# A two-layer trunk on one Trainium2 core: weight rings that outlive a stage, and output products inside the last attention turn

## The diff under test

The rings `w_raw` (three slots), `w_hi` and `w_lo`, and the PSUM banks `main` and `E`, are allotted once in `trunk` and shared by all stages; the stages after the delta layer add one slot of their own (`w_more`), so that their rings keep four. Each stage now loads, and in part splits, the first subs of the next. (1) `norm_and_gates` loads seven subs of the delta stage, splits five and multiplies four (`product`: the q and k tiles of pair 0), with one kstep between two of its gate products. (2) The last delta turn loads three subs of the a_ projection and splits the first. (3) The a_ projection loads three of the attention stage, scales and splits the first; the root and the reciprocal behind its sum of squares move to the attention stage, and `gate_sums` moves behind the first sub. (4) The last attention turn gets 48 ksteps: heads 0 to 7 times the weights of six output tiles, added to the stream and stored (`part`); its places are a new table, and `keep_busy` is gone. It loads three subs of the y_ projection and splits the first; that projection has 26 subs in place of 32, finds heads 0 to 7 in `xh` and `xl`, and loads the other eight. (5) In the last delta turn each of the four o slots has its own wait.

```diff
@@ Turn.steps @@
+            if s[0] in self.done and s[1] < self.done[s[0]]:
+                return False
+            if s[0] == "scale" and s[1] >= self.order.subs and self.unscaled:
+                return False
@@ norm_and_gates, PE @@
             for k in range(KT):
                 pe.wait_ge(normed, k + 1)
+                if k:
+                    product(*divmod(k - 1, KSUB))
...
                 m.then_inc(ab_step, 1)
+            product(1, KSUB - 1)
+            for k in range(KSUB):
+                product(2, k)
...
+            for k in range(KSUB):
+                product(3, k)
@@ delta_layer: turns, SP's o loads, the end of the last turn @@
-            body(Turn(order, 0, behind=False))
+            body(Turn(order, 0, behind=False, done=(AHEAD_LOADS, AHEAD_SPLITS, AHEAD_SUBS)))
...
                         if k == 0:
-                            wait(sp, kept.after(turn, 3, ago=1))
-                            wait(sp, silu.after(turn, 3, ago=1))
-                            wait(sp, z_made.after(turn, 5, ago=1))
                             sp.wait_ge(o_out.sem, 16 * min(EARLY_K // 2, PAIRS - 1))
+                        if k < O_SLOTS:
+                            wait(sp, (kept.after(turn, 2, ago=1), kept.after(turn, 3, ago=1), silu.after(turn, 3, ago=1),
+                                      z_made.after(turn, 5, ago=1))[k])
...
+                        if m == EARLY - 1:
+                            dve.wait_ge(hi_made, SUBS * (PAIRS + 1) + 1 - AHEAD_SPLITS)
+                            nc.vector.tensor_tensor(w_lo[:, 0], w_raw[:, 0], w_hi[:, 0].bitcast(F32), ALU.subtract)
@@ attention_layer, turns and PE @@
-            body(Turn(order, FH - 1, split=False))
-            body(Turn(last_order, FH, front=False, before=order))
+            body(Turn(order, FH - 1, unscaled=True))
+            body(Turn(last_order, FH, front=False, before=order, early=True))
...
-                    if not turn.front and what in ("kout", "vout", "score", "turn", "value"):
-                        keep_busy(BUSY_B)
-                    if what == "kstep":
+                    if what == "kstep" and turn.early:
                         n, k = a
+                        if k == 0:
+                            pe.wait_ge(lo_made, SUBS_B * p + n + 1 - NEXT_SPLITS)
+                            wait(pe, raw_made.after(turn, n + 2, ago=1) if n < 2 else part_made.after(turn, n - 2))
+                        if n == 0:
+                            wait(pe, o_lo.after(turn, k))
+                        cols, width = halves(False)
+                        for hi, x in ((w_hi, xh), (w_hi, xl), (w_lo, xh)):
+                            for e, s in enumerate(cols):
+                                m = nc.tensor.matmul(main[2 * (n % 2) + e][:, 0:width], hi[:, n % split_ring, k, :], x[:, k, s],
+                                                     start=(k == 0 and hi is w_hi and x is xh), stop=(k == KSUB - 1 and hi is w_lo))
...
+                        if turn.fixed and p == 0 and (n, k) == (1, 0):
+                            pe.wait_ge(r_rooted, 1)
+                            gate_sums()
@@ LAST_HEAD_PLACES, two of its lines @@
-        "score": [2.01, 20.01, 27.01, 37.01, 46.01],
+        "score": [6.01, 9.02, 10.01, 20.01, 28.01],
+        "osplit": [2.01, 2.02, 2.03, 2.04, 2.05, 2.06, 2.07, 2.08],
```

More of the change, by code:

```diff
@@ L116, with __init__ @@
 class Turn:
-    def __init__(self, order, p, front=True, behind=True, split=True, before=None, early=False):
+    def __init__(self, order, p, front=True, behind=True, split=True, before=None, early=False, done=(0, 0, 0), unscaled=False):
         self.order, self.p, self.front, self.behind, self.split, self.early = order, p, front, behind, split, early
@@ L122, in __init__ @@
         self.fixed = isinstance(p, int)
+        self.unscaled = unscaled
+        self.done = dict(zip(("load", "split", "kstep", "scale"), (*done, done[1])))
     def has(self, kind):
@@ L455, in _ @@
                                  ).then_inc(wab_in, 16)
+            for g in range(RAW_RING):
+                load_w(g)
             sp.wait_ge(took_a, 10)
@@ L458, in _ @@
             sp.dma_start(scratch["h0"].rearrange("k p t -> p k t"), hT[:]).then_inc(stored, 16)
+            for g in range(RAW_RING, AHEAD_LOADS - 1):
+                load_w(g)
             sp.wait_ge(gate_v, 9)
@@ L494, in _, with product @@
                 m.then_inc(summed, 1)
+            def product(n, k):
+                if k == 0:
+                    pe.wait_ge(w_low, n + 1)
+                at = KSUB * (n % 2) + k
+                pe.wait_ge(low, at + 1)
+                for wt, x in ((w_hi, xh), (w_hi, xl), (w_lo, xh)):
+                    for h in range(2):
+                        m = nc.tensor.matmul(banks[2 * (n // 2) + h][:, 0:HALF], wt[:, n % SPLIT_RING, k, :], x[:, at, h * HALF:(h + 1) * HALF],
+                                             start=(at == 0 and wt is w_hi and x is xh), stop=(at == KT - 1 and wt is w_lo))
+                if k == KSUB - 1:
+                    m.then_inc(sub_used, 1)
             pe.wait_ge(took_a, 10)
@@ L1379, in _, with project_back @@
             turns(dve, body)
-def project_back(nc, top, io, keep, tag, plan, o_dram, w, residual, held=0, out=None):
+def project_back(nc, top, io, keep, tag, plan, o_dram, w, residual, held=0, out=None, after=None, loads=0, splits=0):
     raw_ring, split_ring, o_ring = 4, 2, 4
@@ L1468, in _ @@
                 sp.dma_start(res[:, i % 2, used], residual[m][:, used]).then_inc(res_in[i % 2], 16)
+            for g in range(NEXT_LOADS if after else 0):
+                sp.wait_ge(lo_made, max(range(g, len(subs), raw_ring)) + 1 - splits)
+                sp.dma_start(w_raw[g], after[g]).then_inc(next_in, 16)
+            if after:
+                sp.wait_ge(next_in, 16 * NEXT_LOADS)
         @block.tensor
@@ L1533, in _ @@
                     split(g + split_ring)
+                if after and i == len(plan) - 1:
+                    act.wait_ge(next_scaled, 1)
+                    act.wait_ge(sub_used, len(subs) - 1)
+                    nc.scalar.activation(w_hi[:, 0], w_raw[0], ACT.Copy).then_inc(hi_made, 1)
                 act.wait_ge(h_made, i + 1)
@@ L1791, in turns @@
         def turns(engine, body):
-            body(Turn(order, 0, behind=False))
+            body(Turn(order, 0, behind=False, done=(0, NEXT_SPLITS, 0)))
             body(Turn(order, 1))
@@ L1842, in _ @@
             pe.wait_ge(start, 4)
-            def keep_busy(n):
-                for _ in range(n):
-                    nc.tensor.matmul(main[0][:, 0:HALF], w_hi[:, 0, 0, :], xh[:, 0, 0:HALF], start=True, stop=True)
             def gate_sums():
@@ L2092, in _ @@
             act.wait_ge(fo_out.sem, 16 * FH)
+            for i in range(2):
+                act.wait_ge(part_out[i], 16 * len(range(i, EARLY_B, 2)))
         @block.vector
```

327 lines of the change are left out of this document (233 added, 94 removed).

## The computation

```python
# delta layer: 16 pairs of heads; w_in gives q, k, v, z and two gates per head
u = rms_norm(h, norm_g) @ w_in
c = silu(short_conv(qkv, conv_w))                # 4 taps along the tokens
o, s_new = gated_delta_rule(l2(q), l2(k), v, g, beta, s0)
h = h + (rms_norm(o, out_norm_g) * silu(z)) @ w_out
# shared key side, then attention: 16 heads
k, v, logf = split(rms_norm(h, kv_norm_g) @ kv_w)
q, z = split(rms_norm(h, norm_g) @ w_in_b)
h = h + (attention(q, k, v, logf) * silu(z)) @ w_out_b   # meta tokens dropped at the end
```

## Baseline

| what | value |
|---|---|
| median of three runs | 3618.3 us |
| the profiled execution's own time | 3613.48 us |
| its span, first to last instruction | 3611.7 us |
| PE busy | 3461.8 us (96%) |
| DVE busy, ACT busy | 2400.9 us, 1445.9 us |
| mean granted clock of PE | 0.984 of full speed |
| 512 KB weight loads, issue to landing | 4.0 to 4.2 us |

### Its profile

The page is one execution under the profiler, slowest core; times in us unless marked ns, Lnnn a source line. Parts: engine busy times, 40 slices in busy tenths (PEclk is TensorE's granted clock), DMA queues, the critical chain, the costliest instruction groups (busy, mean ns, idle before and its releaser), DMA issues. The chain is left out here.

```text
span 3611.7 us, 65878 instructions
## 1 busy us (share of the span) xinstructions
PE 3461.8 (96%) x26645; PEld 3350.3 (93%) x26645; DVE 2400.9 (66%) x4566; ACT 1445.9 (40%) x2888; POOL 8.0 (0%) x10
## 2 busy tenths in 40 slices
PE   5899999999999999999978999899999999999799
PEld 3899999999999999999978999799999999999799
DVE  4578888888888878878864322376666666666422
ACT  4344454444454444454433222234444434444322
POOL 0000000000000000000000000000000000000000
PEclk9899999999999999999989999999999999999899
DMA  3344423344423344333354444233343343332443
GB/s 114 97 107 108 107 73 88 91 102 108 102 78 88 91 102 108 94 83 91 87 147 134 153 126 127 76 98 107 94 113 99 86 117 94 105 102 73 145 128 97
DMA packets 699491, 373.80 MB, mean 103 GB/s; under 512 B 125107, under 2 KB 667174, under 8 KB 698630
## 3 DMA queue, kind: packets, MB, share of 16 engines
q1 hardware_dynamic: 604726, 293.09, 31.4%
q10 hardware_dynamic: 94464, 76.50, 6.9%
HBM read 309.39 MB, written 60.14 MB: 102 GB/s over the span
## 5 line engine op out<-in xcount | busy, mean ns | idle before, releaser
L878 PE MATMUL main<-xh,w_hi 128*128 128x280 f32 x3264 | 747.1, 310 | 17.4 <-DVE w_lo L1140 10.7
L878 PE MATMUL main<-xh,w_lo 128*128 128x280 f32 x3264 | 688.0, 292 | 0.0
L878 PE MATMUL main<-xl,w_hi 128*128 128x280 f32 x3264 | 686.5, 292 | 0.0
L878 PEld LDWEIGHTS main<-xh,w_hi 128*128 128x128 f32 x3264 | 511.4, 190 | 22.3 <-DVE w_lo L1140 11.7
L878 PEld LDWEIGHTS main<-xh,w_lo 128*128 128x128 f32 x3264 | 520.8, 189 | 0.0
L878 PEld LDWEIGHTS main<-xl,w_hi 128*128 128x128 f32 x3264 | 518.7, 189 | 0.0
L1897 PE MATMUL b_main<-xh,b_w_hi 128*128 128x272 f32 (+1 forms) x2048 | 454.6, 303 | 0.0
L1897 PE MATMUL b_main<-xh,b_w_lo 128*128 128x272 f32 (+1 forms) x2048 | 426.8, 290 | 0.0
L1897 PE MATMUL b_main<-xl,b_w_hi 128*128 128x272 f32 (+1 forms) x2048 | 426.3, 289 | 0.0
L1897 PEld LDWEIGHTS b_main<-xh,b_w_hi 128*128 128x128 f32 x2048 | 322.8, 189 | 6.5
L1897 PEld LDWEIGHTS b_main<-xh,b_w_lo 128*128 128x128 f32 x2048 | 323.7, 188 | 0.0
(11 more groups left out here) (304 smaller groups left out, 6290.5 us busy)
## 6 DMA issues: line engine op xcount, KB each, us to landing
w_raw<-in_a_w_in SPq DMA_DIRECT2D x192, 512.0 KB, 4.2
b_w_raw<-in_kv_w SPq DMA_DIRECT2D x64, 512.0 KB, 4.1
b_w_raw<-in_b_w_in SPq DMA_DIRECT2D x64, 512.0 KB, 4.2
a_w_raw<-in_a_w_out SPq DMA_DIRECT2D x52, 512.0 KB, 4.0
y_w_raw<-in_b_w_out SPq DMA_DIRECT2D x32, 512.0 KB, 4.1
M<-MT SPq DMA_DIRECT2D x16, 640.0 KB, 3.6
TT<-XT SPq DMA_DIRECT2D x16, 640.0 KB, 4.8
o<-ot ACTq DMA_DIRECT2D x16, 560.0 KB, 3.0
```

The source lines that it names most:

```text
L878: m = nc.tensor.matmul(main[2 * (t % 2) + h][:, 0:HALF], hi[:, n % SPLIT_RING, k, :], x[:, KSUB * (n % 2) + k, h * HALF:(h + 1) * HALF], s ...
```

## Measured

New time over old: 0.988, so faster.

The changed kernel has a median of 3580.7 us over four runs (3579.3 to 3585.5), beside 3624.8 us for the kernel before in the same call. The ratio is 0.988, with a 95% interval of 0.984 to 0.992. A second call with six runs gave 0.992 (0.990 to 0.994). So the gain is near 1%: 29 to 44 us by the two pairs of medians. The forecast was 3570 us with a range of 3553 to 3596.

A forecast was written before the change was run, and what follows sets the result against it. PE was taken as the bound within the turns, its 150 us of idle time lying mostly at stage borders. Terms 9 + 2 + 4.4 + 7 + 22 = 44.4 us off 3613.5 gave 3569, stated as 3570, range 3553 to 3596.

The forecast's parts named there:

- Three of the signs named beforehand as right: PE waits of 14 to 17 us before tile 0's squares, 2 to 3 before attention sub 2; prompt first products.
- three came out on the wrong side: Right: under 1.8 us per feature tile; wrong: gate loop above 33 us, middle turns differing from 98.99 busy at 1.00.
- 1. Front: Gates to delta stage: the end of the first 32 ksteps moves from 133.5 to 124, 9 us gained, 4 to 13.
- The failed step: Gate loop of norm_and_gates: added ksteps make it 4 us longer, with 0 to 8 as bounds.
- my own two workings: Gate loop: PE's excess over DVE makes it 7 us longer, or 5 if its matmuls shrink to 1.14 us.
- the milestone of 124: Front: time at which the first 32 ksteps are done and ACT's next split is released, before at about 133.5.
- ACT's copies: Front: two copies among the squares that feed PE cost 1 to 2 us, taken as 1.5.
- 2 and 3. Last delta turn and a_: Last delta turn wins 2 us (0 to 6); the border from delta to a_ wins 4.4 (2 to 7).
- The o slots' 2 us: Last delta turn: own waits let three o loads leave early, winning 2 us, 0 to 6.
- 4. a_ to attention: Border before attention: root, reciprocal, load and split lie beside sub 0; 7 us gained, 4 to 10.
- 5. Last turn and y_: Last attention turn 25 us longer, y_ projection gains 47.4; net 22 us gained.
- a rival in which PE falls to the lower clock in the last turn or the gate loop: Ksteps alternating with short waits there drop PE's clock: 78 us more, 3647, most of it ending at 3620 to 3660; 5%.

The follow-up runs named there:

- the repeat: The whole change unchanged, measured again with more rounds in a second call: median 3586.3 us, ratio 0.992 to the kernel before.
- e5: The whole change with the old three waits ahead of the first o slot; wait for kqk to first a_ product 135.6 us, whole change 135.5.
- e12: The kernel before, unchanged, traced a second time: wait for kqk 9.97 us, stretch to the first a_ product 140.8 in place of 143.8.
- e6: The whole change without output tiles in the last attention turn (idle matmuls back, 32 subs in y_), prefetch kept: median 3599.2 us.
- e8: Against the whole change with two subs multiplied in idle time and xp cleared first: the inverse's first two steps two ksteps later; median 3578.4 us.
- e9: Against the whole change with two subs multiplied in idle time and xp cleared first: the inverse's first four steps spaced one kstep; 3614.7 us, ratio 1.000.
- e1: The whole change with only five loads and two splits ahead in the front, all 32 ksteps back in the delta stage: 3571.2 us, ratio 0.987.

## Looking back

### Why the prediction was right, and where it was not

The direction and the range were right; the point was 11 us too low, or 16 by the repeat. The gain between the profiled executions is 34.1 us, 10.3 under the 44.4 of the sum: the front gave 4.9 less than forecast and the fall took 7.1, which the sum has no term for; all the rest together gave 1.7 more. Three of the signs named beforehand as right came (the waits of 14.72 and 2.34, and first products within 1 us of the three stages' starts), and three came out on the wrong side: 2.06 us per feature tile in place of under 1.8, a gate loop of 34.8 us where more than 33 was to mean wrong, and a turn in the middle at the lower clock. The last turn, 28 to 29 us longer than its 31, lies at the edge of the 54 to 59 named. By terms:

**1. Front: 9 us forecast, 4.1 measured at sub 4's end,** and 3.1 of these by the distance, since the first gate product happened to come 1.0 earlier. The failed step is the gate loop, which I took as 4 us longer, with 8 as its bound. Of the 32 ksteps 15 stand in it (my sign for being right said 32). The timeline of PE in that loop and at its last tile, in the kernel after, and its last tile before:

```profile
61.14 0.52 PE L536 MATMUL main<-xh,w_hi 128*128 128x280 f32 x2
...
62.11 1.16 PE L550 MATMUL E<-xn,wab 128*64 128x280 f32 x4
63.20 0.53 PE L536 MATMUL main<-xh,w_hi 128*128 128x280 f32 x2
...
86.81 1.16 PE L550 MATMUL E<-xn,wab 128*64 128x280 f32 x4
```

```profile
77.72 1.16 PE L501 MATMUL p_bank<-xn,wab 128*64 128x280 f32 x4 [0.39 <-DVE xn L599]
```

The four gate matmuls take 1.09 us at a clock of 1.00, near the 1.14 that I had for the upper level, but a kstep between them takes 0.97, not 0.77. Together 2.06 per tile, where DVE alone sets 1.56. The first two tiles run at the lower clock (0.55 from 53 to 60). From the first tile's start to the last one's it is 33.6 us in place of 23.6: the loop became 10.1 us longer, where my own two workings had given 7 and 5 and I took 4. The clears began at 111.46, not at 107.3, as the timelines of POOL and of ACT show, with PE's first product behind the sum:

```profile
111.46 1.16 POOL L932 MEMSET MT<- 128x1280 f32 x1 [111.02 <-POOLq L383]
...
118.03 1.18 POOL L937 MEMSET xp<- 128x1296 f32 x1
```

```profile
119.25 0.40 ACT L1098 ACTIVATE xp<-main 128x280 f32<-128x280 f32 x1 [12.54 <-POOL xp L937]
...
125.11 0.74 ACT L1113 ACTIVATE sq<-cqk 128x640 f32<-128x640 f32 x1 [0.89 <-DVE cqk L1284]
...
135.82 1.06 ACT L1074 ACTIVATE w_hi<-w_raw 128x1024 fp32r<-128x1024 f32 x1 [4.75 <-PE main L962]
```

```profile
127.73 1.14 PE L962 MATMUL main<-xh,w_hi 128*128 128x280 f32 x2
```

The second half of that step was right: clears 7.75 us, copy to square 6.6, the new wait 14.72, within the 14 to 17 that I named. So the milestone of 124 came at 127.73. What I left out is the price behind the wait: the clock is 0.50 from 126 to 131, and sub 4 takes 8.1 us, not 6.2. The squares cost nothing where I had put 1.5 for ACT's copies: from their first sum to the first gate product it is 22.6 us (30.59 to 53.17), before 23.2 (30.93 to 54.15).

**2 and 3. Last delta turn and a_: 6.4 forecast, 8.3 measured** (from +1.0 to -7.3). That they are near is in part luck. The o slots' 2 us are nothing (e5), and the border won 4.8 in the a_ wait, near the 4.4 forecast. The wait for `kqk` gave 2.2, but it differs as much between two executions of before (11.99 and 9.97); against e12 the stretch from that wait to the first a_ product won 5.3 us, against the first trace 8.3.

**4. a_ to attention: 7 forecast, 6.1 measured.** The first product came at 2295.47, 1.08 us after the sum; the new wait before sub 2 is 2.34, forecast 2.4.

**5. Last turn and y_: 22 forecast, 21.1 measured** (from -13.0 to -34.1; 22.3 from the last head's gated z on, as in e6). The timeline of DVE in the kernel after, at the gated z of the last head and at the first instruction of the next stage:

```profile
3343.74 0.73 DVE L2371 SCALAR_TENSOR_TENSOR b_znew<-b_zt,b_raw 128x544 f32<-128x544 f32 x1 [0.74 <-ACT b_zt L2169]
...
3404.01 0.06 DVE L1663 MEMSET y_eps<- 128x1 f32 x1 [2.81 <-PEq L1799]
```

The last turn is 28 to 29 us longer, forecast 25, because the first wait is 6.99 and not 5 and the first products run at the lower clock. The rest of it is dense, 52.74 of 53 us busy. The y_ stage won 50.5 us, forecast 47.4: the o tiles of heads 8 to 15 did not stop PE at all. Both terms were 3 us or more too small, and it is luck that they cancel. e6 shows that the tiles, not the prefetch alone, do the larger part.

**6. The clock in the middle.** I had a rival in which PE falls to the lower clock in the last turn or the gate loop, and put it aside by the earlier trace rows. For these two stretches that was right: the gate loop runs at 1.00 from 60 on, and the last turn at 0.95. But the mechanism exists, in the delta turns, where I saw 98.99 us busy at 1.00 and went no further: 7.1 us in the profiled execution. The Trainium skill ("TensorE: Matmul & The Clock Gate", section "A second HAM failure mode: psum-queue depth-cycling") says that short waits between groups of matmuls can make the clock swing between its levels; I wrote that the earlier trace rows does not bear this out; the fall above, e8 and e9 agree with it, in another stage.

What stays open: what decides whether one wait at the start of the inverse brings a fall. In these traces 1.29 us brought one and 2.25 did not, and in e8 0.58 brought one.

### What to carry to other kernels

Work moved ahead is a gain only where the engine that takes it is idle. Beside e1, which moves no product, 16 ksteps in a wait of 13 us won 8.5 us, and 32 ksteps, 15 of them in a loop that they turned from DVE's into PE's, lost 4.2. When a border disappears, list what the next stage's first instructions wait for, in order; here six clears on GpSimd, hidden until then, came to stand before the stage's first matmul. And compare kernels of this kind by one instruction's place in two traces: the medians scatter by more than most of the parts are worth.
